# Spreading the gathers and scatters of a mixture-of-experts kernel, and scattering two experts in one sum

**Profiler page.** How to read it: one execution, slowest core, us unless ns; L and a number is a source line. 1 busy time by engine, 2 the same in 40 slices (tenths; PEclk the granted TensorE clock), 3 DMA queues, 4 the chain that set the end, 5 groups by cost and what they waited for, 6 DMA issues and landing times.

```text
span 1305.7 us, 16253 instructions
## 1 busy us (share of the span) xinstructions
PE 1251.8 (96%) x6018; PEld 985.1 (75%) x6018; DVE 1134.4 (87%) x1039; ACT 967.7 (74%) x998; POOL 66.6 (5%) x49
## 2 busy tenths in 40 slices
PE   9998999999988999999999999999999999999995
PEld 7987888888976786777777777777777777777763
DVE  6776654557788999999999999999999999999997
ACT  5766433345767787888888888888888888888884
POOL 2000510005100110000000000000000000000000
PEclk8998999998998999999999999999999999999998
DMA  9733565553342999999999999999999999999992
GB/s 349 292 130 126 190 212 191 192 192 132 129 161 97 344 349 383 378 394 426 399 414 421 407 395 382 421 405 417 418 409 385 398 405 421 420 408 404 427 411 88
DMA packets 59765, 421.78 MB, mean 323 GB/s; under 512 B 6896, under 2 KB 7056, under 8 KB 9504
## 3 DMA queue, kind: packets, MB, share of 16 engines
q1 hardware_dynamic: 57440, 413.16, 79.7%
q0 software_dynamic: 1856, 7.37, 1.6%
q10 hardware_dynamic: 384, 0.13, 0.0%
HBM read 418.02 MB, written 2.62 MB: 322 GB/s over the span
## 4 chain that ended last, share of the span: by engine, by line
PE 67%; DVE 18%; ACT 7%; DMA 5%; issue 3%; POOL 0%; SPq 0%; DVEq 0%; POOLq 0%; ACTq 0%
PE ps L1648 14%; PE ps L1650 14%; PE ps L1649 14%; DVE rest L1025 12%; PE ps L1887 5%; PE ps L1885 5%; ACT head L625 4%; DMA stage<-units 4%; PE ps L1935 2%; PE ps L1933 2%; PE ps L1903 2%; DMA xa<-x 2%; PE ps L1895 1%; PE ps L2024 1%; PE ps L1741 1%
## 5 line engine op out<-in xcount | busy, mean ns | idle before, releaser
L1025 DVE TENSOR_TENSOR rest<-stage,head 128x2048 fp32r<-128x2048 f32 x391 | 897.9, 2321 | 27.9 <-ACT head L625 27.7
L625 ACT ACTIVATE head<-stage 128x2048 fp32r<-128x2048 f32 x391 | 740.7, 1912 | 37.6 <-PE ps L1650 18.5
L1648 PE MATMUL ps<-head,hT_head 128*128 128x512 f32 x312 | 122.6, 393 | 0.0
L1650 PE MATMUL ps<-head,hT_rest 128*128 128x512 f32 x312 | 122.2, 392 | 0.0
L1649 PE MATMUL ps<-rest,hT_head 128*128 128x512 f32 x312 | 121.9, 391 | 0.0
L1648 PE MATMUL ps<-head,xT_head 128*128 128x512 f32 x240 | 96.2, 401 | 1.6 <-DVE xT_rest L1212 1.0
L693 ACT ACTIVATE hT_head<-ps 128x256 fp32r<-128x256 f32 (+1 forms) x67 | 27.9, 417 | 92.6 <-PE ps L1903 91.9
L1650 PE MATMUL ps<-head,xT_rest 128*128 128x512 f32 x240 | 94.5, 394 | 0.0
L1649 PE MATMUL ps<-rest,xT_head 128*128 128x512 f32 x240 | 94.5, 394 | 0.0
L1885 PE MATMUL ps<-head,xg_even 128*128 128x512 f32 x224 | 91.2, 407 | 0.0
L1648 PE MATMUL ps<-head,xg_even 128*128 128x512 f32 x224 | 90.4, 404 | 0.0
(11 more groups left out here) (286 smaller groups left out, 2040.1 us busy)
## 6 DMA issues: line engine op xcount, KB each, us to landing
stage<-units SPq DMA_DIRECT2D x391, 1024.0 KB, 7.2
ln_rows<-ln_g POOLq DMA_DIRECT2D x4, 512.0 KB, 6.7
ln_rows<-ln_b POOLq DMA_DIRECT2D x4, 512.0 KB, 9.9
rel_bias_by_distance<-rb_rows POOLq DMA_DIRECT2D x1, 1536.0 KB, 10.8
xT_in<-x_channels SPq DMA_DIRECT2D x2, 512.0 KB, 6.8
xa<-x SPq DMA_DIRECT2D x1, 1024.0 KB, 20.9
bias<-rel_bias_by_distance POOLq DMA_DIRECT2D x1, 1024.0 KB, 11.6
out<-xa SPq DMA_DIRECT2D x4, 256.0 KB, 2.0
```

What stands on the lines that cost most here:

```text
L625: act.activation(head_of(k), stage[:, k % STAGE_SLOTS, :], ACT.Copy).then_inc(head_ready, 1)
L1025: dve.tensor_tensor(rest[:, k % STAGE_SLOTS, :], stage[:, k % STAGE_SLOTS, :], head_of(k).bitcast(F32), ALU.subtract).then_inc(rest_ready, 1)
L1648: pe.matmul(dst, lhs_head, rhs_head, start=start, stop=False, skip_group_check=True)
L1650: return pe.matmul(dst, lhs_rest, rhs_head, start=False, stop=stop, skip_group_check=True)
```

**Starting point.**

| | us |
|---|---|
| time, median of 3 runs | 1307.71 (1303.23 to 1308.04) |
| the profiled execution's own time | 1307.51 |
| its span in the trace | 1305.7 |
| PE busy in it | 1251.8 (96%) |
| DVE busy | 1134.4 (87%) |
| ACT busy | 967.7 (74%) |
| chain that ended last | PE 67%, DVE 18%, ACT 7%, DMA 5%, issue 3% |

**Computes.**

```python
def moe_swiglu(x, router_w, w_gate, w_up, w_down):
    logits = xf @ router_w                       # 256 x 8
    top_vals, top_idx = lax.top_k(logits, 2)
    top_w = jax.nn.softmax(top_vals, axis=-1)
    comb = jnp.sum(one_hot(top_idx, 8) * top_w[..., None], axis=1)
    out = 0
    for e in range(8):                           # w_gate[e]: 1024 x 3584, w_down[e]: 3584 x 1024
        ye = swiglu(xf, w_gate[e], w_up[e], w_down[e])
        out = out + comb[:, e:e + 1] * ye
    return out
```

**Modification.** The tables place the extras otherwise. Scatters stand in every second chunk, and so do most gathered pieces, of which most now come singly; the turns of the selection, the weights and the selection itself move to other chunks. Expert 0 is scattered alone; experts 1 and 2, and 3 and 4, are scattered together: four matmuls into one block of PSUM and one add on DVE (12 adds in place of 24). For this the outputs of odd experts have buffers of their own (`ye_head_odd`, `ye_rest_odd`) and `selT` has four places in place of two. Expert 5 is no longer scattered but joins the closing sums beside expert 6. Each user of PSUM banks 6 and 7 now waits for the use before it (`bank_free`) in place of waits written out for each kind.

```diff
-TURN_SEL = {9: 0, 10: 1}
+SELECT = {2: 1, 10: 2}
+GATHER = {3: [(1, 0), (1, 1), (1, 2)], 4: [(1, 3), (1, 4), (1, 5)], 5: [(1, 6), (1, 7)]}
+GATHER.update({13: [(2, 0), (2, 1)], 15: [(2, 2), (2, 3)], 17: [(2, 4), (2, 5)], 18: [(2, 6), (2, 7)]})
+TURN_SEL, WEIGH = {6: 0, 8: 1}, {9: 0}
 for _n in range(1, PAIRS):
-    TURN_SEL[START[2 * _n + 1] - 4] = 2 * _n
-    TURN_SEL[START[2 * _n + 1] + 4] = 2 * _n + 1
-WEIGH = {11: 0}
-for _n in range(1, PAIRS):
-    WEIGH[START[2 * _n + 1] + 5] = _n
-SELECT = {2: 1}
-GATHER = {3: [(1, 0), (1, 1), (1, 2)], 4: [(1, 3), (1, 4), (1, 5)], 5: [(1, 6), (1, 7)]}
-for _at, _n in WEIGH.items():
+    _at = START[2 * _n]
+    TURN_SEL.update({_at - 2: 2 * _n, _at + 7: 2 * _n + 1})
+    WEIGH[_at + 5] = _n
     if _n + 2 < len(SETS):
-        SELECT[_at + 1] = _n + 2
-        for _k in range(0, KD, 2):
-            GATHER[_at + 2 + _k // 2] = [(_n + 2, _k), (_n + 2, _k + 1)]
+        SELECT[_at + 8] = _n + 2
+        _at = END[2 * _n - 1] + 1
+        GATHER.update({_at: [(_n + 2, 0), (_n + 2, 1)], _at + 10: [(_n + 2, 6), (_n + 2, 7)]})
+        GATHER.update({_at + 2 * _k - 2: [(_n + 2, _k)] for _k in range(2, 6)})
...
-SCATTER = {END[_e] + 2 + _b: (_e, _b) for _e in range(EXPERTS - 2) for _b in range(BLOCKS)}
+GROUPS = ((0,), (1, 2), (3, 4))
+SCATTER = {END[_es[-1]] + 2 + 2 * _b: (_n, _b) for _n, _es in enumerate(GROUPS) for _b in range(BLOCKS)}
+CLOSED = (EXPERTS - 3, EXPERTS - 2)
...
+        last_use, prior = {}, {}
+        for c in range(MOE_CHUNKS):
+            uses = [(block_bank(SCATTER[c][1]), "block", SCATTER[c])] if c in SCATTER else []
+            uses += [(6, "turn", (TURN_SEL[c],))] if c in TURN_SEL else []
+            uses += [(7, "weigh", (WEIGH[c],))] if c in WEIGH else []
+            uses += [(piece_bank(*piece), "piece", piece) for piece in GATHER.get(c, ())]
+            for bank, kind, which in uses:
+                prior[kind, which] = last_use.get(bank)
+                last_use[bank] = kind, which
...
-            def scatter(again, e, b):
+            def scatter(again, n, b):
...
-                pe.matmul(ps[:, 6 + b % 2, :], selT[:, e % 2, tok], ye_head[:, cols], start=True, stop=False)
-                pe.matmul(ps[:, 6 + b % 2, :], selT[:, e % 2, tok], ye_rest[:, cols], start=False, stop=True
-                          ).then_inc(scattered, 1)
+                for e in es:
+                    pe.matmul(ps[:, block_bank(b), :], selT[:, e % 4, tok], ye_head[e % 2][:, cols],
+                              start=(e == es[0]), stop=False)
+                    last = pe.matmul(ps[:, block_bank(b), :], selT[:, e % 4, tok], ye_rest[e % 2][:, cols],
+                                     start=False, stop=(e == es[-1]))
+                last.then_inc(scattered, 1)
...
             def close(again, i, h):
...
-                pe.matmul(dst, selT[:, e % 2, tok], ye_head[:, cols], start=False, stop=False, skip_group_check=True)
-                pe.matmul(dst, selT[:, e % 2, tok], ye_rest[:, cols], start=False, stop=False, skip_group_check=True)
+                for e in CLOSED:
+                    pe.matmul(dst, selT[:, e % 4, tok], ye_head[e % 2][:, cols], start=False, stop=False,
+                              skip_group_check=True)
+                    pe.matmul(dst, selT[:, e % 4, tok], ye_rest[e % 2][:, cols], start=False, stop=False,
+                              skip_group_check=True)
```

More of the change, by code:

```diff
@@ L271, in build @@
         head5 = sb("head5", [P, UNIT], F32R)
-        selT = sb("selT", [P, 2, SEQ], F32R)
+        selT = sb("selT", [P, 4, SEQ], F32R)
         xg_sum = sb("xg_sum", [P, KD, 2 * CAP], at=xT_rest_at)
-        ye_head = sb("ye_head", [P, D], F32R, at=xn_at)
-        ye_rest = sb("ye_rest", [P, D], F32R, at=xn_at + 4 * D)
+        ye_head = [sb("ye_head", [P, D], F32R, at=xn_at), sb("ye_head_odd", [P, D], F32R, at=xT_rest_at)]
+        ye_rest = [sb("ye_rest", [P, D], F32R, at=xn_at + 4 * D), sb("ye_rest_odd", [P, D], F32R, at=xT_rest_at + 4 * D)]
         rb_dram = nc.dram_tensor("rel_bias_by_distance", (P, HEADS, SC), F32, kind="Internal").ap()
@@ L344, in piece_bank, with block_bank @@
             return (6, 7, 4, 5)[k % 4] if s == 1 else 6 + k % 2
+        def block_bank(b):
+            return 7 - b % 2
+        last_use, prior = {}, {}
[7 more added lines that the diff above has]
+                last_use[bank] = kind, which
         def gathered(again, s, k):
@@ L842, in ye_heads @@
                         act.wait_ge(unit_used, expert_done(again, e))
-                    act.activation(ye_head[:, h * 512:(h + 1) * 512], ps[:, down_bank(e) + h, :], ACT.Copy,
+                    act.activation(ye_head[e % 2][:, h * 512:(h + 1) * 512], ps[:, down_bank(e) + h, :], ACT.Copy,
                                    scale=slot_w[:, e:e + 1]).then_inc(ye_h, 1)
@@ L893, in take_selT @@
                 act.wait_ge(selT_ps, again * EXPERTS + e + 1)
-                act.activation(selT[:, e % 2, :], ps[:, 6, 0:SEQ], ACT.Copy).then_inc(selT_ready, 1)
+                act.activation(selT[:, e % 4, :], ps[:, 6, 0:SEQ], ACT.Copy).then_inc(selT_ready, 1)
             def experts(again):
@@ L1497, in ye_rests @@
                     dve.wait_ge(ye_h, 2 * (again * EXPERTS + e) + h + 1)
-                    dve.scalar_tensor_tensor(ye_rest[:, cols], ps[:, down_bank(e) + h, :], slot_w[:, e:e + 1],
-                                             ye_head[:, cols].bitcast(F32), ALU.mult, ALU.subtract
+                    dve.scalar_tensor_tensor(ye_rest[e % 2][:, cols], ps[:, down_bank(e) + h, :], slot_w[:, e:e + 1],
+                                             ye_head[e % 2][:, cols].bitcast(F32), ALU.mult, ALU.subtract
                                              ).then_inc(ye_ready, 1)
@@ L1508, in slot_weights, with add_tokens @@
                 last.then_inc(slot_w_ready, 1)
-            def add_tokens(again, e, b):
+            def add_tokens(again, n, b):
                 i, h = divmod(b, 2)
@@ L1514, in add_tokens @@
                 dve.wait_ge(xa_ready, 3)
-                dve.wait_ge(scattered, again * ADDS + BLOCKS * e + b + 1)
-                dve.tensor_tensor(xa[:, i, cols], ps[:, 6 + b % 2, :], xa[:, i, cols], ALU.add).then_inc(added, 1)
+                dve.wait_ge(scattered, again * ADDS + BLOCKS * n + b + 1)
+                dve.tensor_tensor(xa[:, i, cols], ps[:, block_bank(b), :], xa[:, i, cols], ALU.add).then_inc(added, 1)
             def take_back():
@@ L2033, in pieces_done, with bank_free @@
                     pe.wait_ge(xg_gained_act, gained_act_of(again, s, k))
+            def bank_free(again, kind, *which):
+                earlier = prior[kind, which]
+                if earlier is None:
+                    if again:
+                        pieces_done(again, 0)
+                    return
+                kind, which = earlier
+                if kind == "block":
+                    n, b = which
+                    pe.wait_ge(added, again * ADDS + BLOCKS * n + b + 1)
+                elif kind == "turn":
+                    pe.wait_ge(selT_ready, again * EXPERTS + which[0] + 1)
+                elif kind == "weigh":
+                    pe.wait_ge(slot_w_ready, again * PAIRS + which[0] + 1)
+                else:
+                    pieces_done(again, *which)
             def gather_later(again, s, k):
                 pe.wait_ge(sel_ready, again * len(SETS) + s + 1)
[L2038 to L2044, removed]
+                bank_free(again, "piece", s, k)
                 if again or s > 1:
@@ L2048, in gather_later @@
                     gather(s, k)
-            def scatter(again, e, b):
+            def scatter(again, n, b):
                 i, h = divmod(b, 2)
[L2053 to L2057, removed]
-                tok, cols = slice(i * P, (i + 1) * P), slice(h * 512, (h + 1) * 512)
-                pe.wait_ge(ye_ready, 2 * (again * EXPERTS + e) + h + 1)
-                pe.matmul(ps[:, 6 + b % 2, :], selT[:, e % 2, tok], ye_head[:, cols], start=True, stop=False)
-                pe.matmul(ps[:, 6 + b % 2, :], selT[:, e % 2, tok], ye_rest[:, cols], start=False, stop=True
-                          ).then_inc(scattered, 1)
+                es = GROUPS[n]
+                pe.wait_ge(selT_ready, again * EXPERTS + es[-1] + 1)
+                bank_free(again, "block", n, b)
+                tok, cols = slice(i * P, (i + 1) * P), slice(h * 512, (h + 1) * 512)
+                pe.wait_ge(ye_ready, 2 * (again * EXPERTS + es[-1]) + h + 1)
+                for e in es:
[4 more added lines that the diff above has]
+                last.then_inc(scattered, 1)
             def close(again, i, h):
-                e = EXPERTS - 2
-                pe.wait_ge(selT_ready, again * EXPERTS + e + 2)
-                pe.wait_ge(ye_ready, 2 * (again * EXPERTS + e) + 2)
+                pe.wait_ge(selT_ready, again * EXPERTS + EXPERTS)
+                pe.wait_ge(ye_ready, 2 * (again * EXPERTS + CLOSED[-1]) + 2)
```

(9 more changed lines are left out.)

**Outcome.** The edit hardly moved the run time (-0.32%).

| | before | after |
|---|---|---|
| median | 1306.66 us (20 runs) | 1300.72 us (20 runs) |
| range | 1300.01 to 1308.48 | 1296.98 to 1307.14 |
| ratio after/before | | 0.9968 (0.9956 to 0.9979) |
| the profiled execution's own time, its span | 1307.51, 1305.7 | 1307.14, 1305.4 |
| DVE busy | 1134.4 us | 1127.7 us |

By the ratio the change saves 0.32%, 4.2 us (2.7 to 5.7); the two medians are 5.9 us apart. The execution profiled after is the longest of its twenty, so the two spans do not show the gain; what can be read are single stretches and the number of records.

The account below looks back on a forecast made before the run. The prediction took PE, DVE and the weight DMA as all near their limit in the expert chunks, with DVE's adds on the chain. Adds 6 plus spreading 3 minus closing sums 1 saved 8 us: 1299.5 us, range 1291 to 1308 us.

Parts of the forecast that it names:

- The DVE adds: Expert chunks: 12 of 24 adds on DVE go, at least 0.60 us back for most, about 5 to 7 us saved.
- The spread of the gathers: Gathered pieces, one in every second chunk, fit into PE's free time; 3 us saved of 6.4 us lost.
- the 6.4 us lost in two stretches: Gather windows 740 to 800 and 980 to 1040 us, at 398 and 391 against 417 GB/s: 2.7 and 3.7 us lost.
- The longer closing sums: Last light chunks: at most 8 more matmuls, costing under 2 us, partly hidden; entered in the sum as 1 us.
- The strongest way to the other side: Expert chunks: weight stream holds them, freed DVE time idles, added matmuls and later pieces hold PE; about 1309 us, no separate chance.
- The forecast sum of 8 us: Whole kernel: 6 for adds plus 3 for spreading minus 1 for closing sums, 8 us saved, giving 1299.5 us.

**Why the prediction was half right.**

**The main cause.** The kernel is faster because PE's extra work, and the work of DVE and ACT that goes with it, was moved out of bursts. With all extras in their new places but every expert still scattered alone, all 24 adds on DVE kept and the closing sums as before, the kernel took 0.9949 (0.9932 to 0.9966) of the time before, 6.7 us less; the whole change gives 0.9968 (0.9956 to 0.9979), 4.2 us. From the lower-half matmul of chunk 8 to that of chunk 104, which spans most of the expert work, the traces took 747.11 us before, 740.47 us with the new places alone and 742.29 us with the whole change.

PE's records show two parts. A pair of chunks, heavy and light, has 61 matmuls at 0.23 us from start to start and four short transposes, about 14.45 us in all (worked out from the two sums that follow; the shortest pairs without extras took 14.48 us). Two blocks scattered in it add four matmuls, 0.92 us, which gives 15.37; four gathered pieces add 1.92 us, which gives 16.37. The traces show 15.37 and 16.37 us.

The first part is the burst of gathers. The pairs on either side of the one of 16.37 us hold two pieces each, 15.41 us by the same sum, and took 16.04. In each of them one start on PE is about 0.65 us late. In the first PE waits for DVE, where the building of a later selection (758.53 to 759.65 us) stands ahead of what PE needs; in the last it waits for ACT, where the copying of two pieces (0.87 us) does. Five such pairs of the trace before take 16.04 or 16.05 us, about 3.2 us over the sum together (an estimate from these figures). The three other kernels that gather in these bursts show the same pairs, at 16.04 to 16.06 us; where the selection is built elsewhere and two pieces stand with no burst beside them, such a pair takes 15.41 us. This is most of the 4 us measured for these places. The two jobs are read from the chain; no run moved one of them alone.

The second part is the scattered blocks. Sixteen pairs of the kernel before hold no extras; they took 14.48 to 16.16 us, 15.13 on average, and what sets this average was not isolated. A pair with one block takes 14.99 us, no longer than that, and one with two takes 15.37. So a block in every second chunk falls into time that PE does not use otherwise. The changed kernel also has other waits for the PSUM banks and separate output buffers; they were in every kernel with spread blocks and were not tested alone.

**The DVE adds, forecast at 5 to 7 us: the step that failed.** The forecast took the adds for time that would come back, at 0.60 us for most of the twelve, because they stand on the chain that ended last (eight of the 24 do) and DVE is busy for 58.01 of 60 us. With all 24 adds of the kernel before cut to one column, 12.8 us less on DVE, the time fell by 2.5 us (0.9981, 0.9965 to 0.9997), so twelve of them are worth about 1.2 us (an estimate, as half of it). Pairs with scatters took 15.38 and 15.37 us with the adds and 15.39 and 15.36 us without, and the three pairs in which the adds stand on the chain 15.66, 15.34 and 15.07 us with them and 15.66, 15.35 and 15.02 us without. DVE's wait for the SiLU of ACT in the light chunks grew by 9.9 us in its main row. So a place on the chain did not tell what came next when that piece of work got shorter. The Trainium skill (Perfetto Trace Analysis, Identifying the Most-Contended Engine) takes occupancy as a fair measure of how close VectorE is to its limit, and says that for TensorE the share of matmul time is not one. The second half agrees with this trace: the records are 0.39 us long and start every 0.23 us. As for the first, DVE was occupied for 94 to 99% in the 60 us stretches from 560 to 1220 us and so had little room, yet taking 12.8 us of work from it gave 2.5 us: being near its limit was not the same as holding the chunks.

**The spread of the gathers, forecast at 3 us: right in size, in part in its reason.** Undoing the new places of gathers, turns, weights and selections in the changed kernel cost 2.9 us (0.9968 to 0.999); without the merging it cost about 4 us (0.9949 to 0.998). The reason given was that a piece holds PE for 0.96 us, so that two in each of four consecutive chunks outrun the staged weights, while one in every second chunk fits into what PE has free. The 0.96 us are two pieces (a record of eight matmuls, four a piece), 0.48 us each, and most of the loss is the waits for the selection on DVE and the copies on ACT, which the forecast did not have. The 3 us were a share guessed of the 6.4 us lost in two stretches; the extras that left those stretches lowered another, from 417 to 401 GB/s.

**The spreading of the scatters, put at nothing.** The forecast had no term for it. It is worth 2.6 us (0.998, 0.9967 to 0.9992). That the time came out so near the forecast is in part luck: this missing term makes up for about half of what the adds fell short.

**The longer closing sums, forecast at 1 us: on the right side, and twice as large.** Expert 5 puts two more matmuls into each of four of the last light chunks, and these chunks went from 7.6 to 8.05 us. In five traces without it the first closing sum is 57.7 to 58.0 us before the end, in three with it 59.7 to 60.0 us; 2 us. Timed, the step was shown only loosely: adding expert 5 to the closing sums of the unmerged kernel took it from 0.9949 to 0.9977 (0.9961 to 0.9994), but taking it out of the merged one left 0.9964 against 0.9968, each within its interval. By the medians the first step is 0.7 us (1299.31 us at 1305.29 before, and 1300.23 at 1305.54) in place of 3.7: the executions of the second kernel fall into four of 1304.05 to 1307.47 us, with a granted clock of 0.980 or 0.981, and eight of 1298.10 to 1301.57 us, with 0.985 to 0.988. So the 2 us rest on the traces.

**The merging itself is worth nothing that can be measured.** With expert 5 in the closing sums the unmerged kernel is at 0.9977 (0.9961 to 0.9994) and the merged one at 0.9968 (0.9956 to 0.9979). It keeps the matmuls and puts four of them in one chunk. In the changed kernel's trace a pair with such a block again takes 15.38 us, as with one block in each chunk, while one unmerged block in a pair gives 14.99 us. This fits, but that it is why the merging gains nothing was not isolated.

**The strongest way to the other side** was that the weight stream holds the chunks, that freed DVE time only becomes idle, and that the kernel then takes about 1309 us. It named what happened to DVE, most of whose freed time became idle time; that the stream holds the chunks was not shown. It was wrong in the time, as it gave nothing for the bursts. The forecast sum of 8 us was twice the 4.2 us of the ratio, and the adds are what it had too much of.

**What to carry to other kernels.**

Where three resources are busy for 94 to 100% of the time, neither the busy share nor one passage on the chain tells which holds the loop. Take a record that comes once in each period, read the period with and without the extra, and see whether the difference equals the extra's time on PE or on DVE; here it was 0.92 us for four matmuls. Where a period is longer than its matmuls, find the one start that is late and read on the chain which job stood ahead of what PE waited for. Extra matmuls belong where the period has slack, one in each, and not into the last latency-bound chunks; an add saved on an engine beside the one that holds the loop is worth little.

**What the runs showed of the hardware.**

Matmuls of 512 columns in fp32r start 0.23 us apart when nothing holds them, at a granted clock of 1.00, though each record is 0.39 us long. PE timeline of the kernel before:

```profile
716.13 0.39 PE L1933 MATMUL ps<-head,hT_head 128*128 128x512 f32 x1
716.36 0.40 PE L1935 MATMUL ps<-rest,hT_head 128*64 128x512 f32 x1
716.59 0.39 PE L1933 MATMUL ps<-head,hT_head 128*128 128x512 f32 x1
716.82 0.40 PE L1935 MATMUL ps<-rest,hT_head 128*64 128x512 f32 x1
```

The Trainium skill (TensorE: Matmul & The Clock Gate, Wait — 56ns, not 53.3ns?) puts back-to-back matmuls of 512 columns at 215.7 ns once the array is warm; here it is some 6% more. Halving the output partitions (the rows with 128*64) does not shorten the spacing. The DMA share stood at 1.00 at 391 GB/s (merging without the new places, 980 to 1040 us) and at 1.01 at 425 GB/s (changed kernel, 1100 to 1160 us), so in this kernel a share near 1.00 does not tell how much the stream moved.

Late in the changed kernel's profiled execution PE ran at the 1.2 GHz level for about 3 us: matmuls of 512 columns started 0.42 to 0.43 us apart from 1240.60 to 1243.15 us. PE had waited 1.75 us for ACT before 1238.36 us. The kernel with the merging and the old places had a wait of 1.76 us before 1240.19 us and kept a granted clock of 1.00 there; what made the clock fall was not found.
